# PEER's second products taken in turn, its gathers reordered and its multiply-adds spread over slabs 8 to 118

## What was changed

The joint and the low product of a chunk are issued in turn instead of eight joint and then eight low ones, with the wait for the low slab ahead of all. `PICK_AT` starts at slab 8 and goes on by 7/4 slabs (it was 10 and 25/16), and the merge moves from slab 115 to 124. On GpSimd, the first four rows of v are fetched before the wait for the values written aside. In the loop over the picks, the value of pick n is now fetched first, then comes the wait for `mix(n)`, and then the fetch of the row of pick n + 4. Before, value and row of pick n were fetched together after the wait for `mix(n - 4)`. The last of the 16 writes aside is issued from ScalarE's queue, after the last bend.

```diff
@@ -1294,8 +1294,8 @@
 BOTH = ("q_act", "q_dve", "summed", "powered", "turned", "gated", "added", "mixed")
 V_ORDER = ((0, 0), (1, 0), (0, 1), (1, 1))
 V_BANK = (4, 5, 6, 7, 3, 2, 0, 1)
-PICK_AT = {10 + n * 25 // 16: n for n in range(PICKS)}
-MERGE_AT = 115
+PICK_AT = {8 + n * 7 // 4: n for n in range(PICKS)}
+MERGE_AT = 124
 GROUP_AT = {slab_of(g): g for g in range(GROUPS)}
 
 
@@ -1428,7 +1428,7 @@
                     i = n - u0 - STAGED
                     if i == TURN + 2:
                         place_picks()
-                    if 0 <= i < NK and i % STAGED == STAGED - 1:
+                    if 0 <= i < NK - 1 and i % STAGED == STAGED - 1:
                         put_aside(i // STAGED)
 
             @block.tensor
@@ -1538,14 +1538,12 @@
 
                     pe.wait_ge(m_lo.sem, m_lo.at(v + 1))
                     pe.wait_ge(k.hi_done, v0 + v + 1)
-                    for part in (range(0, 5), range(5, KD)) if v == 0 else (range(KD),):
-                        for c in part:
-                            if v == 0 and V_BANK[c] < 3:
-                                pe.wait_ge(gated.sem, gated_before(NK - 1 - (NK - 1 - V_BANK[c]) % 3))
-                            high(v, c)
-                        pe.wait_ge(*k.lo_at[v0 + v])
-                        for c in part:
-                            last = low(v, c)
+                    pe.wait_ge(*k.lo_at[v0 + v])
+                    for c in range(KD):
+                        if v == 0 and V_BANK[c] < 3:
+                            pe.wait_ge(gated.sem, gated_before(NK - 1 - (NK - 1 - V_BANK[c]) % 3))
+                        high(v, c)
+                        last = low(v, c)
                     last.then_inc(k.eaten, 1)
 
                 def last_second():
@@ -1596,24 +1594,33 @@
 
             @block.gpsimd
             def _(pool):
+                def fetch_value(n):
+
+                    pool.indirect_dma_start(seen[:, n:n + 1], None, aside.rearrange("j i t -> (j i t)").unsqueeze(1),
+                                            bass.IndirectOffsetOnAxis(ap=picks[:, 1, n:n + 1], axis=0))\
+                        .then_inc(picked[n % FOUND].sem, 16)
+
+                def fetch_row(n):
+
+                    pool.indirect_dma_start(found[:, n % FOUND], None, v_rows,
+                                            bass.IndirectOffsetOnAxis(ap=picks[:, 0, n:n + 1], axis=0),
+                                            element_offset=l * NK * NK * D).then_inc(picked[n % FOUND].sem, 16)
+
                 pool.memset(keys, 0.0).then_inc(zeroed.sem, 1)
                 pool.iota(count[:], [[1, NK]], base=0, channel_multiplier=0)
                 pool.iota(lane_i, [[1, 1]], base=TS - P, channel_multiplier=1).then_inc(counted.sem, 1)
                 for i in range(NK):
                     split_lo(k, pool, u0 + i)
                 pool.wait_ge(placed.sem, placed.at(16 * ASIDE))
+                for n in range(FOUND):
+                    fetch_row(n)
                 for x in range(2):
                     pool.wait_ge(written[x].sem, written[x].at(8 * NK // STAGED))
                 for n in range(PICKS):
-                    if n >= FOUND:
-                        pool.wait_ge(mixed.sem, mixed.at(n - FOUND + 1))
-                    pool.indirect_dma_start(seen[:, n:n + 1], None, aside.rearrange("j i t -> (j i t)").unsqueeze(1),
-                                            bass.IndirectOffsetOnAxis(ap=picks[:, 1, n:n + 1], axis=0))\
-                        .then_inc(picked[n % FOUND].sem, 16)
-                    pool.indirect_dma_start(found[:, n % FOUND], None, v_rows,
-                                            bass.IndirectOffsetOnAxis(ap=picks[:, 0, n:n + 1], axis=0),
-                                            element_offset=l * NK * NK * D)\
-                        .then_inc(picked[n % FOUND].sem, 16)
+                    fetch_value(n)
+                    if n + FOUND < PICKS:
+                        pool.wait_ge(mixed.sem, mixed.at(n + 1))
+                        fetch_row(n + FOUND)
                 pool.wait_ge(mixed.sem, mixed.at(PICKS))
                 for g in range(ASIDE - 1):
                     pool.dma_start(others[P - TS:P, g * D:(g + 1) * D], sums_aside[g * TS:(g + 1) * TS])\
@@ -1652,6 +1659,10 @@
                     if cut < TD:
                         last = act.activation(hidden[:, i, cut:], made[:, cut:TD], ACT.Gelu)
                     last.then_inc(bent.sem, 1)
+                    if i == NK - 1:
+                        b = i // STAGED
+                        act.wait_ge(bent.sem, bent.at(NK))
+                        act.dma_start(aside[:, STAGED * b:, :], stage[:, b % 2]).then_inc(written[b % 2].sem, 16)
 
                 def keep_sums(g):
```

## The program it belongs to

```python
def one_block(xi):
    q = (xi @ w_query).reshape(B, T, PEER_HEADS, 2, PEER_HALF)
    s = jnp.einsum('bthcd,cnd->bthcn', q, sub_keys).astype(jnp.float32)
    s_top, i_top = lax.top_k(s, PEER_TOPK)
    cand = s_top[..., 0, :, None] + s_top[..., 1, None, :]
    cand_idx = i_top[..., 0, :, None] * PEER_NKEYS + i_top[..., 1, None, :]
    best, pos = lax.top_k(cand.reshape(B, T, PEER_HEADS, PEER_TOPK * PEER_TOPK), PEER_TOPK)
    idx = jnp.take_along_axis(cand_idx.reshape(...), pos, axis=-1)
    gate = jax.nn.softmax(best, axis=-1)
    u = u_tab[idx]
    h = jax.nn.gelu(jnp.einsum('bthkd,btd->bthk', u, xi).astype(jnp.float32), approximate=False)
    w = (gate * h).astype(xi.dtype)
    return jnp.einsum('bthk,bthkd->btd', w, v_tab[idx])
```

## The kernel as it stood

| what | value |
|---|---|
| time, median of 3 runs | 2097.45 us (2096.34 to 2099.74) |
| profiled execution | 2098.77 us, its span 2097.0 us |
| TensorE / VectorE / ScalarE / GpSimd busy | 98% / 78% / 58% / 51% |
| second products of the first layer, 545.1 us to 851.5 us: TensorE busy, 575 to 815 us | 235.9 of 240 us |
| same stretch: VectorE busy | 228.4 of 240 us |
| same stretch: DMA share, rate | 0.97, 354 GB/s |
| TensorE idle ahead of joint products until VectorE's low middle part, both layers | 29.1 us in 74 waits |
| granted TensorE clock, second products | 1.00 |

### One profiled run, no edit

One profiled execution on the slowest core, in us unless ns is written; L12 is line 12 of the kernel. 1 busy time (PEld: TensorE's weight loads), 2 busy tenths in 40 slices (PEclk: granted clock), 3 DMA queues, 4 the chain that ended last, 5 costly groups with the idle time before them and its releaser, 6 DMA issues. The chain is left out here.

```text
span 2097.0 us, 37760 instructions
## 1 busy us (share of the span) xinstructions
PE 2048.8 (98%) x13979; PEld 1889.4 (90%) x13979; DVE 1626.9 (78%) x3108; ACT 1221.9 (58%) x2557; POOL 1065.9 (51%) x604
## 2 busy tenths in 40 slices
PE   8899999999999999999999999999999999999999
PEld 8789998888999999877999888899999988997888
DVE  8658987785699998666699777659999878557776
ACT  6555577776555555655456777655555555555443
POOL 2217987778577771001698777757777315000000
PEclk9999999999999999999999999999999999999999
DMA  5145665555799998553566555569999856335554
GB/s 173 52 156 170 201 198 174 180 181 182 250 355 359 362 363 270 152 160 120 165 201 192 177 176 178 189 212 350 365 360 363 309 178 218 101 122 171 191 191 151
DMA packets 151095, 451.78 MB, mean 215 GB/s; under 512 B 20720, under 2 KB 25584, under 8 KB 150912
## 3 DMA queue, kind: packets, MB, share of 16 engines
q1 hardware_dynamic: 127936, 381.64, 55.4%
q0 software_dynamic: 22688, 67.72, 8.8%
q10 hardware_dynamic: 288, 0.01, 0.0%
HBM read 439.14 MB, written 9.44 MB: 214 GB/s over the span
## 5 line engine op out<-in xcount | busy, mean ns | idle before, releaser
L250 ACT ACTIVATE hi<-raw 128x1024 fp32r<-128x1024 f32 (+2 forms) x705 | 738.6, 1048 | 401.7 <-PE bank L1494 102.2
L259 POOL TENSOR_TENSOR lo<-raw,hi 128x1024 fp32r<-128x1024 f32 x256 | 620.7, 2430 | 195.6 <-ACT hi L250 195.0
L259 DVE TENSOR_TENSOR lo<-raw,hi 128x1024 fp32r<-128x1024 f32 (+2 forms) x449 | 544.0, 1215 | 178.9 <-ACT hi L250 178.1
L1529 PE MATMUL bank<-pe_middle,hi 128*128 128x384 f32 x2048 | 415.5, 344 | 11.4 <-DVE pe_middle L1842 10.5
L1529 PEld LDWEIGHTS bank<-pe_middle,hi 128*128 128x128 f32 x2048 | 348.1, 189 | 19.2 <-DVE pe_middle L1842 18.6
L1483 PE MATMUL bank<-xx,hi 128*128 128x512 f32 x1176 | 305.9, 399 | 0.0
L1494 PEld LDWEIGHTS bank<-xx,lo 128*128 128x128 f32 x2048 | 269.4, 188 | 13.8
L1494 PE MATMUL bank<-xx,lo 128*128 128x256 f32 x2048 | 280.5, 280 | 0.0
L1534 PE MATMUL bank<-pe_middle,lo 128*128 128x192 f32 x2048 | 266.8, 271 | 0.0
L1534 PEld LDWEIGHTS bank<-pe_middle,lo 128*128 128x128 f32 x2048 | 265.7, 191 | 0.0
L1610 POOL DMA_INDIRECT pe_seen<-pe_aside,pe_picks x128 | 200.6, 1567 | 118.3 <-DVE pe_sums_aside L1855 60.7
(11 more groups left out here) (431 smaller groups left out, 3424.2 us busy)
## 6 DMA issues: line engine op xcount, KB each, us to landing
raw<-in_peer_u SPq DMA_DIRECT2D x256, 512.0 KB, 3.5
raw<-in_peer_v SPq DMA_DIRECT2D x256, 512.0 KB, 5.7
raw<-in_w_gate_up SPq DMA_DIRECT2D x44, 512.0 KB, 4.3
raw<-in_w_in SPq DMA_DIRECT2D x34, 512.0 KB, 4.3
raw<-in_gla_w_in SPq DMA_DIRECT2D x24, 512.0 KB, 4.2
raw<-in_w_down SPq DMA_DIRECT2D x22, 512.0 KB, 4.3
raw<-in_w_query SPq DMA_DIRECT2D x16, 512.0 KB, 3.5
pe_aside<-pe_stage SPq DMA_DIRECT2D x32, 256.0 KB, 4.3
```

Source lines behind the costliest of these rows:

```text
L250: act.activation(k.hi[:, n % RING, at_hi:at_hi + x * e], k.raw[:, n % RAW, 0:x * e], ACT.Copy).then_inc(k.hi_done, 1)
L259: eng.tensor_tensor(k.lo[:, n % RING, at_lo:at_lo + x * e], k.raw[:, n % RAW, 0:x * e], k.hi[:, n % RING, at_hi:at_hi + x * e].bitcast(F32 ...
L1529: pe.matmul(k.bank[V_BANK[c]][:, 0:2 * TD], cols, middle[:, v % 2].rearrange("p s t -> p (s t)"), start=(v == 0), stop=False, skip_group_c ...
```

## Measured

Change in run time: +28.4%.

The changed kernel takes 2692.75 us (median of 4 runs, 2683.86 to 2700.70) against 2096.89 us before: ratio 1.284, 95% interval 1.2814 to 1.2865. The profiled execution has a span of 2694.2 us, 597.2 us more than before.

A forecast was written before the change was run, and what follows sets the result against it. TensorE was taken to bound the kernel where the change acts. Per layer, 18 us, 63 links of 8.1 us (510 us) and 23 us make 551 us against 306 us, 490 us longer in two layers: 2585 us, range 2490 to 2710 us.

The forecast's parts named there:

- The main cause: GpSimd fetches value n + 1 only after mix n and row n + 4, and mix n + 1 needs it: 490 us longer.
- The size of a link: One turn from mix to mix in the second products: 7.6 to 9.4 us, taken as 8.1 us.
- multiply-add's end to GpSimd's fetch: GpSimd's reaction after mix n ends, from 577.90 to 578.17: 0.27 us.
- row fetch: GpSimd's fetch of row n + 4, ahead of the fetch of value n + 1: 1.21 us.
- gap between fetches: Time on GpSimd between the row's fetch and the value's fetch: 0.30 us.
- start of the value fetch until its value is taken up: Landing of value n + 1 after its issue: at least 4.4 us, median 6.2 us under a full DMA load.
- weight and multiply-add: VectorE's work on a pick after its value lands: about 1.4 us, with the row's 1.28 us.
- The number of links: Turns of the fetch chain in each layer's second products: 63, together 510 us.
- The slabs at the two ends: Second-product slabs outside the chain, per layer: 8 slabs of 18 us before it and 10 last slabs of 23 us.
- high end of a link: Upper sum for one turn of the fetch chain, with the value's median landing of 6.2 us: 9.4 us.
- the alternation saves nothing: On TensorE, a slab of second products takes 2.30 us grouped, and eight pairs in turn again 2.30 us.
- the wider spacing gives back 14 us: Fewer multiply-adds on neighbouring slabs could return about half of TensorE's 29.1 us idle for VectorE's low middle part.

## Afterwards

### Why the prediction was right, and which of its terms were off

**The main cause: right.** The prediction said that the new order on GpSimd makes a chain: the multiply-add of pick n ends, then comes the fetch of the row of pick n + 4, then the fetch of the value of pick n + 1, then its landing, then the multiply-add of pick n + 1. The measured outcome, 2692.75 us in place of 2096.89 us, is this chain. With the values fetched four picks ahead again and all the rest of the change kept, the kernel took 2092.89 us. With the new order alone in the kernel before, it took 2713.74 us. VectorE waited 630.2 us for landing values, in 120 waits, 60 per layer, and TensorE waited for VectorE. Before, a value was fetched four picks ahead, and with 3.75 us from one multiply-add to the next (232.5 us from 576.6 to 809.1 us, 62 of them) it had some 13 us to land; its latency cost nothing. In the new order it stands between two multiply-adds, and VectorE, which works in order, passes the wait on to the slab splits behind it.

**The size of a link: too small.** A link is one turn of this chain. The prediction took 8.1 us; it was 9.15 us in the first layer (549.0 us from the first weight to that of pick 60, in 60 links) and 9.22 us in the second. The terms, predicted and measured as means of the first layer's 60 links:

| term of a link | predicted, us | measured, us |
|---|---|---|
| multiply-add's end to GpSimd's fetch | 0.27 | 0.60 |
| row fetch | 1.21 | 1.70 |
| gap between fetches | 0.30 | 0.31 |
| start of the value fetch until its value is taken up | 4.9, between 4.4 and 6.2 | 5.15 |
| weight and multiply-add | 1.4 | 1.39 |
| sum | 8.1 | 9.15 |

The measured end of a multiply-add is the start of VectorE's next instruction. The prediction took start plus length; read so, the first term measures 0.52 us and not 0.60 us.

The step that failed is the one that put the row fetch and GpSimd's start at what one early pick had shown; they made 0.8 of the 1.05 us. That pick was not typical. There the row fetch began at 579.42 us, 0.83 us into a slab split of VectorE, and took 1.21 us. In the new order it begins 0.05 to 0.36 us into one, in each of the first layer's 60 links, and in both cases it ends about 0.81 us behind that split. The page of the kernel before gives 1.57 us as the mean of the value fetches, which came first behind the wait there. The other step is that less loaded DMA engines would bring the value in 4.9 us. The DMA share did fall, from 0.97 to 0.46, but the value took 5.15 us. With the row fetch behind the value fetch the link fell to 6.82 us and the kernel to 2411.41 us, so the row fetch did stand in the chain with its whole length.

By the Trainium skill, DMA: Bandwidth & Descriptors, Anatomy of one DMA, a DMA issued by GpSimd has a fixed cost of about 2.0 us whatever its size, most of it the receipt of the write. The trace agrees only at its lower edge: the shortest landing of a value of 4 bytes per partition was 2.3 us, the median 4.6 us, in the run with the new order alone, and the measurement decides.

**The number of links: slightly too high.** It was 63 in the prediction and 60 in the traces. The last rows need no buffer, so behind the value of pick 60 the last three values are fetched with no wait between them. The slabs at the two ends were taken at 18 and 23 us and took 24 and 31 us; the last end now starts with pick 60 at slab 113 and holds 15 slabs, not 10. The sum per layer is 24 + 549 + 31 = 604 us, where 551 us were predicted, so that the total came out 108 us above the predicted 2585 us, inside the range of 2490 to 2710 us.

**That the range held is in part luck.** The measured time lies 17 us below its top. The prediction's own high end of a link, 9.4 us, gives 63 x 9.4 + 18 + 23 = 633 us per layer and 2751 us in all, so the top of the range lay below what the sum allowed. With 63 links of the measured 9.15 us and the predicted ends the time would have been 2720 us, outside the range. Three links too many (24 us a layer) hid part of what each link lacked (63 us a layer). (The sum as it stood, 2097 and 490 us, gives 2587 us.)

**That the alternation saves nothing: right.** A slab takes 2.30 us in both orders by the trace. With the values four ahead, products in groups gave 2094.50 us and products in turn 2092.89 us, with everything else equal and scatters that overlap. No wait of TensorE for the low slab shows up in the list of waits with the products in turn; those that it lists ahead of the joint product are for the low part of the middle values, 7.0 us in 22 waits in the first layer.

**That the wider spacing gives back 14 us: wrong.** Without the chain, the rest of the change brought 2 us without the alternation and 3 us with it (2094.50 and 2092.89 against 2096.37 us). The step read 29.1 us of idle time, both layers together, and took half of it. But that figure adds the idle time of two rows of the page before, the matmuls (10.5 us) and the weight loads (18.6 us), which lie idle at the same time. TensorE's matmuls alone waited 5.5 us in 17 waits in the first layer before, and 5.4 us in 17 waits with the wider spacing and products in groups. The step was right that there would be fewer multiply-adds on neighbouring slabs: 16 such pairs in place of 28. But in the trace before only 12 of the 28 made TensorE wait, and with the new spacing 14 of the 16, for 0.18 to 0.26 us each. The picks also started some 4 us earlier there (569.1 in place of 573.8 us for the first weight), which did not shorten the stage noticeably.

**The lower clock did not set the time.** Between 575 and 1130 us the mean granted clock was 0.79, and the joint and the low product of a chunk together took 0.53 us after an idle time and not 0.29 us. But VectorE still waited for the value at each of the 60 links, about 5 us, with its slab work done. TensorE's slower slabs lay under that wait.

### What to carry to other kernels

When fetches are reordered, write down for each operand how many steps ahead of its use it is issued, and which wait of the in-order engine now stands before it. A small transfer that is moved behind the wait for the previous step costs its full latency per step (here 5.2 us, and 2.0 us of the larger fetch ahead of it). In the profile such a chain showed here as several engines and the DMA far from full, with each waiting for the next in a ring; and an operand on the chain is better fetched ahead than fetched faster (swapping the two fetches gave 281 us, fetching ahead 600 us).

### What the runs showed of the hardware

- A lightly loaded DMA system did not make the small gather fast: at a DMA share of 0.46 a value was taken up 5.2 us on average after its fetch began, against landing times of 4.4 to 7.4 us at 0.97.
- GpSimd's instruction for a gather is held up by VectorE's. In the changed kernel's first layer (560 to 1120 us) the 105 gathers that began while VectorE was splitting a slab all ended 0.80 to 0.84 us after that split, however far into it they began; they took 1.10 to 1.98 us. The 18 that began with VectorE idle took 0.94 to 0.96 us. A row fetch right behind the wait therefore took 1.70 us, and a value fetch in its place, which starts a quarter of a microsecond sooner, 1.95 us. By the Trainium skill, SBUF — State Buffer, Who interferes with whom, a VectorE instruction with two inputs in SBUF, as the split is, contends with a GpSimd instruction that reads SBUF. The timing of the trace fits that, but no run here takes apart what the gather waits for.
